# The prologue of a two-layer diffusion trunk: filter taps made twice, the second time with weights over the norms; sine layers by token blocks; x's tiles spread over the filter groups

**Profiler page.** One profiled execution on the slowest core, in us unless ns is written; L12 is line 12 of the kernel. 1 busy time (PEld: TensorE's weight loads), 2 busy tenths in 40 slices (PEclk: granted clock), 3 DMA queues, 4 the chain that ended last, 5 costly groups with the idle time before them and its releaser, 6 DMA issues.

```text
span 2447.5 us, 39068 instructions; the slowest of 8 cores (2423.0 to 2447.5 us)
## 1 busy us (share of the span) xinstructions
PE 2073.3 (85%) x12832; PEld 1074.3 (44%) x12832; DVE 1172.1 (48%) x1807; ACT 902.2 (37%) x1574; POOL 768.0 (31%) x996
## 2 busy tenths in 40 slices
PE   4487768887888789999999787878787899999997
PEld 1133426444544534444444364445445344444444
DVE  4847434665666854303031636756678543031223
ACT  2241345836840136030203658378401360302111
POOL 1334232624403225161514025234032151514230
PEclk8698879998989889999999899999898999999999
DMA  9356737518235371564431043132353503222203
GB/s 185 44 164 196 217 100 147 85 47 157 68 113 175 124 138 31 86 95 67 72 53 18 1 139 64 38 127 82 95 177 120 117 1 52 44 43 35 35 1 138
DMA packets 155574, 225.73 MB, mean 92 GB/s; under 512 B 10067, under 2 KB 125523, under 8 KB 154451
## 3 DMA queue, kind: packets, MB, share of 16 engines
q0 software_dynamic: 86272, 74.79, 21.0%
q1 hardware_dynamic: 69108, 148.44, 18.4%
HBM read 256.04 MB, written 41.94 MB: 122 GB/s over the span
## 4 chain that ended last, share of the span: by engine, by line
PE 65%; DVE 10%; issue 8%; DMA 7%; ACT 7%; POOL 1%; SPq 1%; ACTq 1%; DVEq 0%; POOLq 0%
PE psG L1859 9%; PE psG L1840 9%; PE psO L1859 5%; PE psS L1859 5%; PE psO L1840 4%; PE psS L1840 4%; PE psS L1003 3%; PE psG L1388 3%; PE psG L446 3%; DMA wm<-w_mod 3%; ACT PT L1272 2%; PE psS L1547 2%; PE psG L1009 2%; DVE u L619 2%; DMA xst<-x_in 1%
## 5 line engine op out<-in xcount | busy, mean ns | idle before, releaser
L1752 POOL TENSOR_TENSOR act<-rl 128x512 bf16<-128x512 bf16 x256 | 274.6, 1075 | 254.3 <-ACT rl L1875 253.9
L1935 DVE SCALAR_TENSOR_TENSOR xT<-psG,modv,xT 128x512 f32<-128x512 f32 x128 | 95.9, 751 | 517.7 <-PE psG L1859 517.7
L1875 ACT ACTIVATE rl<-psG 128x512 bf16<-128x512 f32 x128 | 76.3, 596 | 462.3 <-PE psG L1840 459.8
L1840 PE MATMUL psG<-hT,wr 128*128 128x512 bf16 x1024 | 232.7, 380 | 0.0
L1859 PE MATMUL psG<-act,wr 128*128 128x512 bf16 x1024 | 231.5, 379 | 0.0
L446 PE MATMUL psG<-ad,fw 128*128 128x512 bf16 x512 | 134.5, 417 | 63.1 <-DVE ad L622 30.6
L1840 PEld LDWEIGHTS psG<-hT,wr 128*128 128x128 bf16 x1024 | 100.6, 98 | 122.1 <-issue 2.2
L1859 PEld LDWEIGHTS psG<-act,wr 128*128 128x128 bf16 x1024 | 100.2, 98 | 120.8
L1297 DVE TENSOR_TENSOR PT<-PT,ebt 128x576 bf16<-128x576 bf16 (+7 forms) x256 | 115.4, 468 | 52.2 <-ACT PT L1272 43.6
L724 DVE SCALAR_TENSOR_TENSOR tmpn<-xT,modA,rstd 128x512 f32<-128x512 f32 x128 | 108.3, 889 | 64.9 <-ACT hT L732 40.4
L1003 PE MATMUL psS<-wnext,hT 128*128 128x512 bf16 x512 | 128.6, 397 | 6.5 <-ACTq L206 4.2
(11 more groups left out here) (255 smaller groups left out, 3896.8 us busy)
## 6 DMA issues: line engine op xcount, KB each, us to landing
fw<-fwd SPq DMA_DIRECT2D x32, 512.0 KB, 4.9
khat<-kst SPq DMA_DIRECT2D x64, 256.0 KB, 5.1
fo<-fo SPq DMA_DIRECT2D x32, 512.0 KB, 5.8
kb<-khat SPq DMA_DIRECT2D x32, 512.0 KB, 4.0
io<-io SPq DMA_DIRECT2D x64, 256.0 KB, 4.0
wr<-w_up POOLq DMA_DIRECT2D x16, 1024.0 KB, 8.6
wr<-w_down POOLq DMA_DIRECT2D x16, 1024.0 KB, 8.5
ebt<-biasbank SPq DMA_DIRECT2D x16, 960.0 KB, 13.7
```

The costliest lines, as they stand in the source:

```text
L1752: pool.tensor_tensor(out=actv[:, fc, b * 512:(b + 1) * 512], in0=rl[g % 2][:, :], in1=rl[g % 2][:, :], op=ALU.mult).then_inc(sq_done.h, 1)
L1840: m = pe.matmul(BANKS[n % 4], lhsT=wts[fc // 4][:, k, (fc % 4) * 128:(fc % 4 + 1) * 128], rhs=hT[:, k, b * 512:(b + 1) * 512], start=(k == ...
L1875: act.activation(out=rl[g % 2][:, :], in_=BANKS[g % 4], func=AF.Relu).then_inc(relu_done.h, 1)
L1935: dve.scalar_tensor_tensor(out=xT[:, dc, bs], in0=BANKS[n % 4], scalar=modv[:, l, 40 + dc:41 + dc], in1=xT[:, dc, bs], op0=ALU.mult, op1=A ...
```

**Starting point.**

| what | us |
|---|---|
| median of 3 runs (2444.38 to 2557.42) | 2446.78 |
| the profiled execution's own time | 2448.54 |
| its span, core 3, the slowest | 2447.5 |
| spans of the eight cores | 2423.0 to 2447.5 |
| end of the prologue: first matmul of the pool phase | 358.6 |
| TensorE, VectorE, ScalarE, GpSimd busy over the span | 2073.3, 1172.1, 902.2, 768.0 |

**Task.**

```python
h = sin(f1_freq * (z @ f1_w + f1_b))       # z (L, 33)
h = sin(f2_freq * (h @ f2_w + f2_b))       # 64 wide
k = (h @ f3_w).reshape(L, DIRS, ORDER, 256) * decay
k = k / (sum(abs(k), axis=0) + 1e-6)       # over all positions
```

**Modification.**

- The sine layers go block by block through all engines. ScalarE does the scale and bias (with frequency over 2 pi folded in), VectorE two operations on 512 columns instead of four passes over 2048, ScalarE the sine with its scale.
- The taps of both layers are made first, for the norms alone: products into a ring of four `kdr` tiles, absolutes, sums. One over the norm is exp(-ln(sum)) on ScalarE. The third weights are multiplied by it and stored in five forms for each layer (`ws`: forward, backward, minus backward, sum, difference).
- The taps are made a second time with those weights. Their product with the decay is `adt` itself; for the tiles of even positions the first backward tap is masked by a second copy of the tokens, `h2m`, and a tile has two matmuls for each half. Layer 0's second pass stands ahead of group 0, layer 1's after groups 0 to 3, four tiles each. Three banks take turns (`KB`).
- The x tiles stand one after each of the groups 4 to 19, with three buffers; block sums after groups 18, 19, 21, 22; logarithm and exponential after 19, 20, 23, 25; four shifts after each of the groups 21 to 28. All squares are VectorE's.
- The slabs' loads wait for the decay table and stand behind w3; their matmuls stand after pairs 11 and 27 of the first pass, after the second pass of layer 0, and after groups 1, 4 and 8.

```diff
-            slab(0)
+            pool.wait_ge(w3_zero.h, w3_zero.at(2))
             for l in range(2):
                 pool.dma_start(out=w3[l][l * 64:(l + 1) * 64, :], in_=f3_w[l]).then_inc(w3_ld.h, 16)
+            pool.wait_ge(dec_ld.h, dec_ld.at(16))
+            slab(0)
             slab(1)
...
+            def normed_taps(l, t):
...
+                for half in range(2):
+                    bank = bank_free(second(l, t, half))
+                    if t < 8:
+                        pe.matmul(bank, lhsT=tokens(t), rhs=wf[:, :], start=True, stop=False)
+                        m = pe.matmul(bank, lhsT=h2m[:, t * 128:(t + 1) * 128], rhs=(wb, wbn)[half][:, :],
+                                      start=False, stop=True)
+                    else:
+                        m = pe.matmul(bank, lhsT=tokens(t), rhs=(wp, wd)[half][:, :], start=True, stop=True)
+                    m.then_inc(kd_mm.h, 1)
...
+            for g in range(32):
+                if g + 1 < 32:
+                    taps((g + 1) // 16, (g + 1) % 16)
+                if g >= 1:
+                    norm((g - 1) // 16, (g - 1) % 16)
+                if g in (11, 27):
+                    ada(g // 16)
+            norm(1, 15)
             for t in range(16):
...
+                normed_taps(0, t)
+            ada(2)
+            for n in range(32):
                 filters(n)
...
+                if n < 4:
+                    for t in range(4 * n, 4 * n + 4):
...
+                        normed_taps(1, t)
+                if n in (1, 4, 8):
+                    ada(3 + (1, 4, 8).index(n))
+                if 0 <= n - X_AT < 16:
+                    x_tile(n - X_AT)
+                if n in (18, 19, 21, 22):
+                    ssq((18, 19, 21, 22).index(n))
...
+            def over(l):
+
+                act.wait_ge(kn_mm.h, kn_mm.at(16 * (l + 1)))
+                if l == 1:
+                    act.wait_ge(wab_done.h, wab_done.at(2))
+                for cb in range(2):
+                    act.activation(out=rnf[:, cb * 512:(cb + 1) * 512], in_=NB[cb], func=AF.Ln,
+                                   bias=eps_ap).then_inc(rnf_done.h, 1)
+                act.wait_ge(rnf_done.h, rnf_done.at(2 * l + 2))
+                act.activation(out=rnf[:, :], in_=rnf[:, :], func=AF.Exp, scale=-1.0).then_inc(rn_done.h, 1)
...
+            for g in range(32):
+                absolute(g)
+                if g == 15:
+                    over(0)
+                if g == 25:
+                    weights(0)
+                if g == 28:
+                    even_tokens()
+            over(1)
+            weights(1)
...
+            for g in range(32):
+                if g >= NKD:
+                    dve.wait_ge(abs_done.h, abs_done.at(g - NKD + 1))
+                for cb in range(2):
+                    decayed(kdr[g % NKD][:, cb * 512:(cb + 1) * 512], 2 * g + cb, g % 16)
+                if g == 23:
+                    weights(0)
+            masked_tokens()
             for l in range(2):
                 for t in range(16):
...
+                    for half in range(2):
+                        decayed(adt[l][:, half, t, :], second(l, t, half), t)
+                    if l == 0 and t == 10:
+                        weights(1)
...
+                if n in (19, 20, 23, 25):
+                    b = (19, 20, 23, 25).index(n)
                     act_rstd(b, QB[b % 2], rstd)
...
+                if 21 <= n < 29:
+
+                    for k in range(4):
+                        act_shift(0, 0, (n - 21) // 2, (n - 21) % 2 * 4 + k, tmpn)
```

More of the change, by code:

```diff
@@ L309, in prologue @@
         kh_st = [sig("kh_st0"), sig("kh_st1")]
[L310 removed]
+        x_ld = [sig(f"x_ld{i}") for i in range(NX)]
         sg_done, silu_done, w2_zero, w3_zero = sig("sg_done"), sig("silu_done"), sig("w2_zero"), sig("w3_zero")
@@ L320, in prologue, with first, second @@
         x_tr, x_ev0, x_ev1 = sig("x_tr"), sig("x_ev0"), sig("x_ev1")
+        def first(l, t, half):
+            return 2 * (l * 16 + t) + half
+        def second(l, t, half):
+            return 64 + first(l, t, half)
+        X_AT = 4
         def tokens(tile):
@@ L464, in pe_prog @@
                     n = li * 4 + b
[L465 to L469, removed]
+                    if li == 1:
+                        pe.wait_ge(sine_pre.h, sine_pre.at(b + 1))
+                        pe.wait_ge(h_done.h, h_done.at(b + 1))
@@ L470, in pe_prog @@
+                    pe.matmul(SB[b], lhsT=wmat[0:kdim, :], rhs=src[0:kdim, b * 512:(b + 1) * 512], start=True,
                               stop=True).then_inc(sine_mm.h, 1)
-                if li == 0:
-                    ada(0)
+            pe.wait_ge(sine_pre.h, sine_pre.at(8))
             taps(0, 0)
-            for t in range(16):
[L475 to L480, removed]
@@ new lines, in act_prog @@
+            for n in range(8):
+                li, b = n // 4, n % 4
+                act.wait_ge(sine_mm.h, sine_mm.at(n + 1))
+                if li == 1:
+                    act.wait_ge(sine_red.h, sine_red.at(b + 1))
+                act.activation(out=pre[:, b * 512:(b + 1) * 512], in_=SB[b], func=AF.Identity,
+                               scale=fb[:, 2 * li:2 * li + 1], bias=fb[:, 2 * li + 1:2 * li + 2]
+                               ).then_inc(sine_pre.h, 1)
+                if n >= 1:
+                    sine(n - 1)
@@ L512, in absolute @@
+            sine(7)
             def absolute(g):
@@ new lines, in dve_prog, with x_tile @@
+                    if l == 0 and t == 10:
+                        weights(1)
+            for l in range(2):
+                for which, tap in enumerate((0, 2)):
+                    dve.tensor_scalar(out=nw[:, l, which * 6:(which + 1) * 6],
+                                      in0=sm(l * PL + C_CW + tap * 6, 6), scalar1=sm(C_FLAG), scalar2=-1.0,
+                                      op0=ALU.mult, op1=ALU.mult)
+            def x_tile(i):
+                for hb in range(2):
+                    dve.wait_ge(x_tr.h, x_tr.at(2 * i + hb + 1))
+                    dve.tensor_copy(out=xT[:, 4 * hb:4 * hb + 4, i * 128:(i + 1) * 128],
+                                    in_=XB[hb].rearrange("p (k t) -> p k t", k=4)
+                                    ).then_inc((x_ev0, x_ev1)[hb].h, 1)
@@ L627, in dve_prog, with squares @@
+            def squares(b, half):
+                dve_squares(b, range(4 * half, 4 * half + 4))
+            for i in range(8):
+                x_tile(i)
             dve.wait_ge(ada_mm.h, ada_mm.at(NADA))
```

307 lines of the change are left out of this document (133 added, 174 removed).

**Effect.** The edit saved 1.7% of the run time.

The changed kernel takes 2404.03 us (median; 2403.35 in the profiled execution) against 2445.58 for the kernel before in the same measurement: ratio 0.9832, interval 0.981 to 0.9855, a gain of 41.5 us. The prediction was 2384 (2360 to 2408). The direction and the range held, the forecast's own range of 2372 to 2397 did not, and the time is within 2% where 0.80 was given to more.

The account below looks back on a forecast made before the run. The prologue was taken as bound stage by stage, by VectorE, slab loads, TensorE, x loads and shifts; its end moving from 358.6 to 295.5 took 63.1 off 2448.54, less 1.8 for the median: 2384, range 2360 to 2408.

Parts of the forecast that it names:

- (A) to (D): Prologue up to group 4: sine layers, first tap pass to 76.5, layer 0's second pass to 102.5, groups 0 to 3 to 139.8.
- The sine stage: Sine layers at the prologue's start: layer one from 11.1 us, eight blocks back to back, taps from 25.7.
- The gap and second pass: After the first pass: last absolute and norm 2.2 us, layer 0's 32 products 21.0, weights 2.8; 26.0 in all.
- The groups 0 to 3: Filter groups each followed by four second-pass tiles of layer 1: 37.3 us with stalls, ending at 139.8.
- rival 2: TensorE falls to 1.2 GHz in both tap passes, lengthening first pass, second pass and groups 0 to 3: 2404; chance 0.14.
- (E): Groups 4 to 19 with one x tile each: 5.5 us a group, 90 us with slab products, to 229.8.
- Rival 1: Loads of x don't bound groups 4 to 19; group and tile take 4.5 us, time 2368; chance 0.20.
- rival 3: Groups 4 to 19 take 7.0 us each at 225 GB/s, time 2408; chance 0.10.
- (F): From the last x tile to the pool phase: squares on VectorE, eight groups of four shifts, last groups; 65.7 us, to 295.5.
- The sum: Prologue's end moves from 358.6 to 295.5 us, a gain of 63.1, giving 2384.
- The table load: ScalarE's table load costs 1.28 us by the trace row (2384), or 1.38 more drain each by the skill page (near 2387).

Follow-up runs that it names:

- e10: Changed kernel with slab loads and their products in their old places (slab 0 ahead of w3, no wait for decay): ratio 0.9892 to the kernel before.
- e6: Changed kernel with half the squares on ScalarE, block sums and shifts one group earlier, kst of groups 20 to 31 on VectorE: 2386.04 us.

**Why the prediction came out as it did.**

- **(A) to (D)** held as a sum: the four stages missed group 4 by 0.5 us (139.3 for 139.8). Inside, errors cancel, and that is luck. The sine stage began at 9.2 and not at 11.1, since no slab was beside its loads (with slab 0 ahead again, in e10, it began at 11.9 in the mean of the cores). The gap and second pass took 22.2 and not 26.0. The groups 0 to 3 took 40.6 and not 37.3, as the clock was low in two of them, group 0 and group 2 behind its stall (0.58 and 0.57), and the working had it once, for 1.6 us. That the clock would hold in the first pass held too (0.90), and with it rival 2 falls although its time, 2404, is the measured one.
- **(E)** was mis-sized: 5.88 us a group and not 5.5, about 6 us in all. The working used the mean of a stretch whose share was 0.77; at full share the rate was 267 GB/s in the mean of the cores, 5.9 us for 1.57 MB. Rival 1 (4.5 us) and rival 3 (7.0) are both out.
- **(F)** is the step that failed: "16 x 0.62", and four shifts at "0.83 each as now". The row of squares comes from a place where GpSimd stood idle (its next kst operation is at 296.73, the squares at 291.31). The change puts squares and scales beside kst; they took 0.98 and 1.02. On core 7 the 16 squares took 15.2 us and not 10, the first scale came 18.9 us behind the last x tile and not 12.3, a group with shifts took 5.5 us and not 4.5, and from group 19's tile to the pool phase it was 77.8 and not 65.7. (The forecast's own terms, 12.3, eight times 4.5 and twice 1.5, give 51.3 behind group 28 and not 50.1, so 1.2 us of the miss lies in the addition.) The kernel before has scales of 1.22 to 1.75 us beside kst in its trace, in no row that the forecast used. The runs with a short and a moved kst show the cause. The Trainium skill, GPSIMD Engine Reference, section Specifications, says that GpSimd's SBUF interfaces are shared with VectorE and contend with its instructions that have two SBUF inputs. The traces agree (a scale 0.75 us without kst beside it and 1.30 or 1.75 with it), and the forecast did not reckon with it.
- **The sum** was set against core 3's 358.6; the mean of the cores before was 356.5 (2.1 us), and the slowest core gained 6.6 less in the medians than the mean core in its prologue. Why the slowest core gained less stays open.
- **The table load**: the one before the first logarithm (47.71) takes 1.28 us and the next instruction starts 0.02 us later; the one in the sine layers starts 0.02 us behind the instruction before it and is followed after 0.01. So the sum went by the row rightly.

**What to carry to other kernels.**

Take an instruction's duration from a row where the same neighbours are busy as will be after the change; an operation with two SBUF operands on VectorE has one price with GpSimd idle and another beside it (here 0.75 us and up to 1.76). A part that a longer chain covers can be worth nothing alone and its full length once that chain is moved, as the sine blocks here, so cost such parts together. Where DMA share nears 1, count bytes at the rate of a full stretch, not of a mean one, and give it a range: it was 251 to 274 GB/s by core in the changed kernel from 145 to 230 us, and 259 to 307 in e10 from 170 to 230.

**What was not expected of the hardware.**

Figures are of the changed kernel. VectorE's scale of 128x512 f32 took 0.75 us alone and three of them 3.64 beside GpSimd's sum and difference; these in turn went from 1.27 to 1.72. VectorE's products, which have one operand in PSUM, were 0.68 us throughout, also the 46 of the second passes that lie wholly beside a kst operation, and kst beside them stayed at 1.27. VectorE makes GpSimd's sum and difference in 0.69 us each (e6).

Which of the two engines pays is not fixed. On core 3 GpSimd was waiting when the 16 squares began; they kept their pace of 0.61 us to the end, and the kst operation that started among them took 4.10:

```profile
235.00 9.72 DVE L780 TENSOR_TENSOR hT<-xT 128x512 bf16<-128x512 f32 x16
...
241.75 4.10 POOL L406 TENSOR_TENSOR kst<-ke,ko 128x512 f32<-128x512 f32 x1 [6.93 <-ACT ko L601]
```
